# First projection tile from unnormalised inputs, chunk by chunk, and the inputs in one queue in order of use

## The diff under test

For tile 0 VectorE writes x times norm weight without the inverse norm, one chunk of 128 features at a time as it arrives. Units 0 to 3 of tile 0, and unit 0 of tile 1, go chunk by chunk: for each chunk the three products are advanced together, in three banks. The inverse norm of tile 0 is formed beside unit 0 and applied to the products: its square to the product of the two convolution factors, and itself to the convolution's result, which is two more VectorE operations in each of those four units. ScalarE copies the gate product of these units out of its bank early. The normalised tile 0, which units 4 to 7 use, is written later, beside units 0 and 1 of tile 3. The first four weight blocks come in four parts each, and all inputs but tile 0 and the constants go through GpSimd's queue, without waits, in the order blocks 0, 1, 2, tile 1, block 3, tiles 2 and 3, output weights.

```diff
...
 
     def beside_units(nm):
         q, m, sc = squares(nm), sums(nm), scales(nm)
-        if nm == ("n0", 1):
-            return [[], [[], q[0:2], q[2:4] + m[0:2]], [m[2:4], [("fin", nm)], sc[0:3]], [sc[3:6], sc[6:8]]]
+        if nm == ("n0", 2):
+            return [[[], [], q[0:1], q[1:2]], [m[0:1] + q[2:3], m[1:2] + q[3:4], m[2:3]],
+                    [m[3:4] + [("fin", nm)], sc[0:2], sc[2:5]], [sc[5:8], []]]
         return [[q[0:1], q[1:2] + m[0:1], q[2:3] + m[1:2]], [q[3:4] + m[2:3], m[3:4], [("fin", nm)]],
                 [sc[0:3], sc[3:6], sc[6:8]], []]
 
-    for a, b in zip(squares(("n0", 0)), sums(("n0", 0))):
-        put(a, b)
-    put(("fin", ("n0", 0)), *scales(("n0", 0)))
-    for tt in range(3):
+    def unit_by_chunks(j, tt, beside=()):
+
+        for gi in range(3):
+            bk.take("mb", ("unit", j, tt, gi))
+        for i in range(4):
+            put(("chunks", j, tt, i))
+            fill(beside, i)
+        put(("conv", j, tt))
+
+    n0, n1 = ("n0", 0), ("n0", 1)
+    put(("sq", n0, 0, 2), ("raw", 0), ("raw", 1))
+    unit_by_chunks(0, 0, [[("sq", n0, 2, 2), ("raw", 2), ("raw", 3)],
+                          [("sqm", n0, 0, 2), ("sq", n0, 4, 2), ("raw", 4), ("raw", 5)],
+                          [("sqm", n0, 2, 2), ("sq", n0, 6, 1), ("raw", 6), ("sq", n0, 7, 1), ("raw", 7)],
+                          [("sqm", n0, 4, 2), ("sqm", n0, 6, 1), ("sqm", n0, 7, 1), ("fin", n0)]])
+    unit_by_chunks(1, 0)
+    unit_by_chunks(2, 0, [[], [], [], squares(n1)])
+    put(*sums(n1)[0:3])
+    unit_by_chunks(3, 0, [[], sums(n1)[3:4] + [("fin", n1)] + scales(n1)])
+    for tt in (1, 2):
         f = beside_units(("n0", tt + 1))
         for j in range(4):
-            unit(j, tt, f[j])
+            if (j, tt) == (0, 1):
+                unit_by_chunks(j, tt, f[j])
+            else:
+                unit(j, tt, f[j])
+    again = scales(("n0", 0))
     for j in range(4):
-        unit(j, 3)
+        unit(j, 3, [[], again[4 * j:4 * j + 2], again[4 * j + 2:4 * j + 4]])
         if j < 2:
             put(("win", j + 4))
     bk.resize("mb", 8)
...
                     _, j, tt, gi = st
                     slot, w = win_slot(j)
                     wv = w.rearrange("p (k t n) -> p k t n", k=8, t=3)
-                    pe.wait_ge(*win_in[slot].at(j))
+                    for i in range(4):
+                        pe.wait_ge(*(win_part[j][i].at("w") if j < 4 else win_in[slot].at(j)))
                     bank_free(st)
                     for k in range(8):
                         pe.wait_ge(*dve_done.at(("sc", ("n0", tt), k)))
                         ins = q.matmul(bank(st), wv[:, k, (1, 2, 0)[gi], :], As(k, tt), start=(k == 0), stop=(k == 7))
                     ins.then_inc(*pe_done.up(st))
+                elif kind == "chunks":
+                    _, j, tt, i = st
+                    wv = win_slot(j)[1].rearrange("p (k t n) -> p k t n", k=8, t=3)
+                    pe.wait_ge(*win_part[j][i].at("w"))
+                    for k in (2 * i, 2 * i + 1):
+                        pe.wait_ge(*dve_done.at(("raw", k) if tt == 0 else ("sc", ("n0", tt), k)))
+                        for gi in range(3):
+                            if k == 0:
+                                bank_free(("unit", j, tt, gi))
+                            ins = q.matmul(bank(("unit", j, tt, gi)), wv[:, k, (1, 2, 0)[gi], :], As(k, tt),
+                                           start=(k == 0), stop=(k == 7))
+                            if k == 7:
+                                ins.then_inc(*pe_done.up(("unit", j, tt, gi)))
                 elif kind == "oc" and st[1] in ("w_out", "w_o"):
                     _, which, oc, tt = st
                     wv = panel(oc).rearrange("p (k n) -> p k n", k=8)
...
                     q.activation(out=ninv(nm), in_=bank(("norm", nm)), func=AF.Ln, bias=ccol_eps,
                                  scale=1.0 / N_FEAT.get(nm[0], float(D))).then_inc(*act_done.up(("read", ("norm", nm))))
                     act.wait_ge(*act_done.at(("read", ("norm", nm))))
+                    if nm == ("n0", 0):
+                        q.activation(out=rsq, in_=ninv(nm), func=AF.Exp, scale=-1.0).then_inc(*act_done.up("rsq"))
+                        act.wait_ge(*act_done.at("rsq"))
                     q.activation(out=ninv(nm), in_=ninv(nm), func=AF.Exp, scale=-0.5).then_inc(*act_done.up(st))
                 elif kind == "conv":
                     _, j, tt = st
...
                         act.wait_ge(*dve_done.at(("read", ("unit",) + conv_of[conv_no[st] - 2][1:] + (1,))))
                     act.wait_ge(*pe_done.at(g))
                     q.copy(out=E.at((conv_no[st] % 2) * 2 * K, TT, F32), in_=bank(g)).then_inc(*act_done.up(("read", g)))
+                    if tt == 0 and j < 4:
+                        b = ("unit", j, tt, 2)
+                        if j >= 2:
+                            act.wait_ge(*dve_done.at(("z", j - 2, 0)))
+                        act.wait_ge(*pe_done.at(b))
+                        q.copy(out=gate_copy(j), in_=bank(b)).then_inc(*act_done.up(("read", b)))
                 elif kind == "taps":
                     _, l, j, tt = st
                     g = ("up", l, j, tt, 0)
...
 
             for st in steps:
                 kind = st[0]
-                if kind == "sc":
+                if kind == "raw":
+                    c = st[1]
+                    dve.wait_ge(*x_in[0][c // 2].at("x"))
+                    q.tensor_scalar(out=As(c, 0), in0=H(c, 0), scalar1=ccol(C_ATTN + c), scalar2=None,
+                                    op0=ALU.mult).then_inc(*dve_done.up(st))
+                elif kind == "sc":
                     _, nm, c = st
                     dve.wait_ge(*act_done.at(("fin", nm)))
+                    if nm == ("n0", 0):
+                        dve.wait_ge(*pe_done.at(("unit", 3, 0, 2)))
                     col = N_GAIN[nm[0]]
                     if col is None:
                         q.tensor_tensor(out=ndst(nm, c), in0=nsrc(nm, c), in1=ninv(nm), op=ALU.mult).then_inc(
...
                     q.tensor_tensor(out=Dg.at(m0, TT, F32), in0=bank(u), in1=E.at((i % 2) * 2 * K, TT, F32),
                                     op=ALU.mult).then_inc(*dve_done.up(("read", u)))
                     dve.wait_ge(*dve_done.at(("read", u)))
+                    raw_x = tt == 0 and j < 4
+                    if raw_x:
+                        dve.wait_ge(*act_done.at("rsq"))
+                        q.tensor_tensor(out=Dg.at(m0, TT, F32), in0=Dg.at(m0, TT, F32), in1=rsq,
+                                        op=ALU.mult).then_inc(*dve_done.up(("normed", j)))
+                        dve.wait_ge(*dve_done.at(("normed", j)))
                     if tt < NTT - 1:
                         q.tensor_copy(out=hj, in_=Dg.at(m0 + 2040, 2, F32)).then_inc(*dve_done.up(("hal", j, tt)))
                     q.tensor_scalar(out=y, in0=Dg.at(m0 - 8, TT, F32), scalar1=ccol(C_SCW + j), scalar2=None,
...
                     dve.wait_ge(*dve_done.at(("y1", j, tt)))
                     q.scalar_tensor_tensor(out=y, in0=Dg.at(m0, TT, F32), scalar=ccol(C_SCW + 16 + j), in1=y,
                                            op0=ALU.mult, op1=ALU.add).then_inc(*dve_done.up(("y2", j, tt)))
-                    dve.wait_ge(*pe_done.at(b))
                     dve.wait_ge(*dve_done.at(("y2", j, tt)))
-                    q.tensor_tensor(out=Bs(j, tt), in0=bank(b), in1=y, op=ALU.mult).then_inc(
-                        *dve_done.up(("read", b)))
-                    dve_done.after[("z", j, tt)] = dve_done.value
+                    if raw_x:
+                        dve.wait_ge(*act_done.at(("fin", ("n0", 0))))
+                        q.tensor_tensor(out=y, in0=y, in1=ninv(("n0", 0)), op=ALU.mult).then_inc(
+                            *dve_done.up(("y normed", j)))
+                        dve.wait_ge(*dve_done.at(("y normed", j)))
+                    if raw_x:
+                        dve.wait_ge(*act_done.at(("read", b)))
+                    else:
+                        dve.wait_ge(*pe_done.at(b))
+                    q.tensor_tensor(out=Bs(j, tt), in0=gate_copy(j) if raw_x else bank(b), in1=y, op=ALU.mult).then_inc(
+                        *dve_done.up(("z", j, tt)))
+                    if not raw_x:
+                        dve_done.after[("read", b)] = dve_done.value
                 elif kind == "oc":
                     add_to_h(st, st[2], st[3])
                 elif kind == "down":
...
                 slot, w = win_slot(j)
                 q.dma_start(out=w, in_=win_d[j], max_dma_last_dim=4096).then_inc(*win_in[slot].up(j, 16))
 
-            q.dma_start(out=cb.at(0, 512), in_=cb_d[:, :], max_dma_last_dim=4096).then_inc(*cb_in.up("cb", 16))
-            pool.wait_ge(*x_in[1].at("x"))
-            load_win(0)
-            pool.wait_ge(*x_in[3].at("x"))
-            load_win(1)
-            pool.wait_ge(*win_in[1].at(1))
-            load_win(2)
```

(40 more changed lines are left out.)

## The program it belongs to

```python
def rms_norm(x, g):
    y = x * lax.rsqrt(jnp.mean(x * x, axis=-1, keepdims=True) + EPS)
    return y * g

def short_conv_mixer(h, w_in, conv_w, w_out):
    b_gate, c_gate, u = jnp.split(h @ w_in, 3, axis=-1)
    return (b_gate * causal_dwconv(c_gate * u, conv_w)) @ w_out

h = x + short_conv_mixer(rms_norm(x, attn_norm[0]), w_in, conv_w, w_out)   # D = 1024, S = 2048
```

## The kernel as it stood

| | us |
|---|---|
| median of 3 runs | 1576.83 |
| profiled execution, its own time | 1579.12 |
| its span (slowest core, core 1) | 1577.6 |
| spans of the 8 cores | 1565.1 to 1577.6 |
| TensorE busy | 1530.3 (97%) |
| VectorE busy | 1096.8 (70%) |
| ScalarE busy | 563.4 (36%) |

### Profiler output for the unedited kernel

How to read it: one execution, slowest core, us unless ns; L and a number is a source line. 1 busy time by engine, 2 the same in 40 slices (tenths; PEclk the granted TensorE clock), 3 DMA queues, 4 the chain that set the end, 5 groups by cost and what they waited for, 6 DMA issues and landing times.

```text
span 1577.6 us, 23644 instructions; the slowest of 8 cores (1565.1 to 1577.6 us)
## 1 busy us (share of the span) xinstructions
PE 1530.3 (97%) x8088; PEld 736.3 (47%) x8088; DVE 1096.8 (70%) x1873; ACT 563.4 (36%) x1013; POOL 85.7 (5%) x117
## 2 busy tenths in 40 slices
PE   4899999999999999999899999999999999999996
PEld 1344444444444444444356666654444444444442
DVE  2686656877778997776566555436877777777777
ACT  2221123322222222245646666743432222222243
POOL 0000000030300000000000000100000000000000
PEclk9999999999999999999999999999999999999998
DMA  8711311331312131201111111330421213131105
GB/s 179 175 29 32 61 41 28 65 76 27 54 27 46 36 60 28 41 1 29 42 19 23 24 21 17 62 64 10 71 41 27 49 19 54 27 54 27 28 1 213
DMA packets 47604, 76.10 MB, mean 48 GB/s; under 512 B 19520, under 2 KB 21312, under 8 KB 46464
## 3 DMA queue, kind: packets, MB, share of 16 engines
q0 software_dynamic: 25600, 47.45, 18.5%
q1 hardware_dynamic: 21888, 27.14, 5.8%
HBM read 107.61 MB, written 8.39 MB: 74 GB/s over the span
## 4 chain that ended last, share of the span: by engine, by line
PE 95%; DMA 3%; DVE 1%; issue 0%; ACT 0%; SPq 0%; DVEq 0%; ACTq 0%; POOLq 0%
PE ps L651 39%; PE ps L666 19%; PE ps L625 10%; PE ps L642 7%; PE ps L753 4%; PE ps L735 4%; PE ps L737 4%; PE ps L681 3%; PE ps L614 2%; PE ps L702 2%; DMA sb_W<-w_in 2%; DMA sb_h<-xT 1%; PE ps L720 1%; PE ps L710 1%; PE ps L751 0%; DVE sb_h L891 0%
## 5 line engine op out<-in xcount | busy, mean ns | idle before, releaser
L651 PE MATMUL ps<-sb_A,sb_W 128*128 128x512 bf16 x2816 | 629.6, 379 | 0.0
L651 PEld LDWEIGHTS ps<-sb_A,sb_W 128*128 128x128 bf16 x2816 | 275.6, 98 | 332.2
L666 PE MATMUL ps<-sb_B,sb_W 128*128 128x512 bf16 x1408 | 329.7, 379 | 0.0
L873 DVE TENSOR_TENSOR sb_h<-ps,sb_h 128x512 f32<-128x512 f32 x384 | 259.9, 686 | 68.6 <-PE ps L642 47.5
L808 ACT ACTIVATE sb_E<-sb_E,sb_cst 128x512 f32<-128x512 f32 x176 | 127.2, 723 | 323.9 <-DVE sb_E L947 323.9
L666 PEld LDWEIGHTS ps<-sb_B,sb_W 128*128 128x128 bf16 x1408 | 137.8, 98 | 166.2
L801 ACT COPY sb_Dg<-ps 128x512 f32<-128x512 f32 x176 | 103.1, 586 | 271.3 <-PE ps L651 267.2
L941 DVE TENSOR_SCALAR sb_E<-sb_Dg,sb_cst 128x512 f32<-128x512 f32 x176 | 86.2, 490 | 145.5 <-ACT sb_Dg L801 145.1
L625 PE MATMUL ps<-sb_A,sb_W 128*128 128x512 bf16 x768 | 172.4, 386 | 12.6 <-DMA sb_W<-w_in 12.6
L947 DVE SCALAR_TENSOR_TENSOR sb_E<-sb_Dg,sb_cst,sb_E 128x512 f32<-128x512 f32 x176 | 132.7, 754 | 18.4
L944 DVE SCALAR_TENSOR_TENSOR sb_E<-sb_Dg,sb_cst,sb_E 128x512 f32<-128x512 f32 x176 | 132.4, 752 | 18.4
(11 more groups left out here) (93 smaller groups left out, 1008.4 us busy)
## 6 DMA issues: line engine op xcount, KB each, us to landing
sb_W<-w_up POOLq DMA_DIRECT2D x44, 512.0 KB, 5.3
sb_W<-w_down POOLq DMA_DIRECT2D x10, 1024.0 KB, 10.0
sb_W<-w_in POOLq DMA_DIRECT2D x8, 768.0 KB, 8.4
sb_h<-xT SPq DMA_DIRECT2D x3, 2048.0 KB, 12.6
outT<-sb_h SPq DMA_DIRECT2D x3, 2048.0 KB, 6.5
sb_h<-xT SPq DMA_DIRECT2D x4, 512.0 KB, 9.8
sb_W<-w_out POOLq DMA_DIRECT2D x1, 2048.0 KB, 15.1
sb_W<-w_o POOLq DMA_DIRECT2D x8, 256.0 KB, 8.3
```

Of the source, the lines that this page charges most:

```text
L651: ins = q.matmul(bank(st), wv[:, k, half, :], As(k, tt), start=(k == 0), stop=(k == 7))
L666: ins = q.matmul(bank(st), dn_slot(gi)[:, j - GROUPS[gi][0], oc * 128:(oc + 1) * 128], ab(j, tt), start=((gi, j) == todo[0]), stop=((gi, j ...
L873: q.tensor_tensor(out=H(oc, tt), in0=bank(product), in1=H(oc, tt), op=ALU.add).then_inc(*dve_done.up(("read", product)))
```

## Timing with the edit

New time over old: 0.9981, so close to no change.

| | before | after |
|---|---|---|
| median of 14 runs each, us | 1575.15 | 1572.31 |
| ratio, 95% interval | | 0.9981 [0.9973, 0.999] |
| profiled execution, us | 1579.12 | 1571.24 |
| its span, slowest core | 1577.6 (core 1) | 1569.6 (core 6) |
| VectorE busy in the span, us | 1096.8 | 1105.7 |

The change made the kernel faster by 0.19%, 2.8 us by the medians. That lies within 2%, but 1572.31 is above the forecast range, and the gain is a fifth of the 15 us forecast. Disturbed runs, in which one die ran at a lower clock, are left out of the ratio and not of the medians.

A forecast was written before the change was run, and what follows sets the result against it. The opening was taken as bounded by loads waiting for each other and the norm, afterwards by loads alone. Unit 3 ending at 42 instead of 58.5 gains 16 us, less 2 for VectorE, net about 15: 1562 us, range 1554 to 1571.

The forecast's parts named there:

- within 2%: Whole kernel: the changed time stays within 2% of the old one, chance 0.95; faster by over 2% 0.03, slower 0.02.
- the forecast range: Whole kernel: the time after the change lies at 1554 to 1571 us, with 1562 us predicted.
- the 15 us forecast: Whole kernel: net gain of about 15 us, 1.0%, from 16 us in the opening less 2 us for VectorE.
- The waits of the opening are loads and the norm; with the norm off the path the loads become the limit.: Opening: chained loads and tile 0's norm bound it; weight-block waits sum to 12.6 us; afterwards gapless loads set the limit.
- all these loads in at 40: Opening: tile 0, four blocks and tile 1 take 35 us; begun at about 5 us, they are in at 40.
- Unit 3 of tile 0 ends at about 42 us.: Opening after the change: loads are in at 40 us, and this unit ends at about 42.
- VectorE gives back 2 us, in which TensorE waits for banks.: Tiles 0 and 3: eight more multiplications of 0.68 us, eight raw-x writes and eight scalings cost TensorE an estimated 2 us.
- In the kernel before, unit 3 of tile 0 ends at 58.5 us.: Old kernel's opening: the unit ends some 3.5 us ahead of 62.0, where 40 matmuls end, so the gain is 16 us.

## Looking back

### Why the direction was right and the size wrong

The main cause of the small gain is VectorE, which gave back about three quarters of the lead that the change won. Call the end of unit 3 of tile 0 (tile 0 is the first 512 positions, and a unit is 24 matmuls on one tile) the end of the opening, and the first matmul with the output weights the mark. On the median of the eight cores the change brought the end of the opening forward by 8.8 us, from 52.2 to 43.4. The 688 matmuls from there to the mark are the same in both kernels; they took 148.5 us on every core before, and 154.1 to 155.4 after, median 155.0. With the two multiplications by the inverse norm left out of the changed kernel they took 151.5 us on every core, with the late scalings of tile 0 left out too 150.2, and with one tap of the convolution fewer as well 148.9. The time went the same way: 1572.31 us for the change, 1569.15 without the multiplications, 1567.25 with all three gone, and the ratio to the kernel before from 0.9981 [0.9973, 0.999] to 0.9953 [0.9939, 0.9967]. For the multiplications alone the ratio's interval, [0.9936, 0.9978], just touches that of the change, but the slowest core's spans lie apart: 1566.8 to 1567.5 us against 1568.7 to 1572.1.

The forecast missed by more than VectorE, because it measured the lead from an opening that was late in the profiled execution.

- *The waits of the opening are loads and the norm; with the norm off the path the loads become the limit.* Right. The first unit started at 11.23 us instead of 21.74, and block 3 of the weights, at 37.38 us, was what unit 3 of tile 0 waited for last, where the forecast had all these loads in at 40. Each half alone, as tried, gained nothing. With the new load order alone the kernel took 1575.48 us: tile 0 then waited until 17.9 us for the matrix of ones, which the new order puts behind weights. With the new computation alone it took 1580.64 us, 0.37% slower: the first block landed at 21.2 us, and VectorE had the extra work all the same.

- *Unit 3 of tile 0 ends at about 42 us.* Nearly right: it ended at 42.3 to 44.8 over the eight cores, median 43.4. On the slowest core it was 44.8: its first 12 matmuls took 4.52 us (2.6 at 0.216 us each), and the granted clock was 0.91 and 0.92 in the tens from 30 and from 40 us, after TensorE had waited 1.42 us for ScalarE and 0.93 us for block 3. That pace cost 1.9 of the 2.8 us by which this core was late.

- *VectorE gives back 2 us, in which TensorE waits for banks.* This step failed in size and in kind: it was 6.5 us on the median core, and of the 3.9 us of waits on the slowest core 2.3 were for scaled chunks of tile 2. The 2 us were estimated from a count of operations and VectorE's being nearly full; what was needed was its queue. On that core VectorE runs in plan order from 43.95 us: eight scalings of tile 1 (5.4 us), the last unit of tile 0 with two more operations (5.4), three units of tile 1 (3.9 each), and, ahead of and behind the last of these, the scalings of tile 2 (5.5). That is 28 us and ends near 72. TensorE's 104 matmuls of the same time, 96 of tile 1 and 8 for a sum of squares, take 22.5 us from 44.8 and end near 67.3, 4.5 us sooner. TensorE used part of that for the first five matmuls of tile 2 and waited 2.6 us in three pieces; 1.4 us more of waits lie beside tile 3. The Trainium skill, "VectorE: DVE Perf Modes", in its section on the TRN2 errata, gives an fp32 `tensor_tensor` add of 512 elements as 691 ns; each of the added multiplications took 0.69 us in the trace, which agrees.

- *What a wait costs can be more than its length.* After TensorE had waited 1.98 us and then been fed one chunk at a time, nine matmuls took 3.63 us, and the granted clock in the ten from 70 us was 0.83. With the multiplications left out the wait was 0.38 us, the nine took 2.10 us, and the clock stayed at 1.00. The slow matmuls follow each other at 0.43 us, the others at 0.216, the two levels of 1.2 and 2.4 GHz. The Trainium skill, "TensorE: Matmul & The Clock Gate", in its section "Wait — 56ns, not 53.3ns?", has 426.7 and 215.7 ns for 512 columns at the two levels, and the trace agrees. Waits that are alike need not cost alike: with the new load order alone every core waited 0.86 us and then three or four times about 0.29 us at the start of tile 1, and the nine matmuls behind that took 2.10 us on four cores and 3.5 us or more on the other four.

- *In the kernel before, unit 3 of tile 0 ends at 58.5 us.* This is the other step that failed. It is true of the slowest core of the profiled execution, 58.4, and of no other: the eight cores ended it at 47.6 to 58.4, median 52.2, and in a second profile of the same kernel at 48.0 to 52.5, median 50.7. The profiled span was 1577.6 us, while the slowest core's span over 17 other runs of that kernel has a median of 1572.8 and 1576.8 at most. So about 5 us of the forecast gain were not there to be had in a usual run. By the spans of the timed runs the change moved the slowest core from 1572.8 to 1570.45 us and the median core from 1569.25 to 1568.7; with all the named work taken off VectorE the two stand at 1565.6 and 1562.8.

So the forecast had 16.5 us from the opening, 58.5 to 42, less 2, and rounded the 14.5 to 15. On the median core it was 8.8 less 6.5. Of the 12.2 us between, about 6.3 are the base (58.5 for 52.2), 4.5 are VectorE beyond the 2 us allowed for, and 1.4 the later end of unit 3. The first of these is rough, since by the second profile of the old kernel it would be 7.8. The direction came out right by the mechanism forecast: the opening came forward by more than VectorE took back.

Of VectorE's 6.5 us, 3.5 go to the multiplications, 1.3 to the late scalings and 1.3 more go with the removed tap. The tap was there before the change too, so that share is work the change did not add but ran into by being earlier. No kernel with the matrix of ones loaded first was tried, so how much the loads alone could bring with it stays open. With the loads alone, and no work added to VectorE, the matmuls behind the opening still took 151.3 to 153.0 us.

### What to carry to other kernels

When a change lets the bottleneck start earlier, redo the sum for the next engine as a queue: list what it must do, in its own order, between two dates, and see which engine's list ends last; a count of extra operations is not enough, and a wait that results can also slow the matmuls behind it, as the one of 1.98 us did here and the one of 0.38 us did not. Before a wait is booked as a gain, read the same stretch on every core, and ask whether the profiled execution is a usual one. Counting one stretch with the same matmuls in every kernel separates what the start won from what came behind it. Moving a correction behind a product moves it to whichever engine reads the product, and that engine pays once for each product.

### What the runs showed of the hardware

The cores differ in the opening and hardly anywhere else. The start of the first matmul with the output weights spread over 10.8 us among the cores in the first profile before, 4.5 us in the second, 3.5 us after the change, and 7.7 us with the multiplications, the late scalings and one tap left out. In each of these profiles nearly all of that was there already at the end of unit 3 of tile 0 (10.8, 4.5, 2.5 and 7.7 us); the 688 matmuls behind it took the same time on every core, within 0.02 us where no unit waited for long, and within 1.4 us after the change, where VectorE was the limit. The loads varied among the cores: block 3 started its matmuls at 37.4 us on one core after the change and at 40.7 us on a core of the kernel with that VectorE work left out, with the same loads in the same order.
